# Score matmuls with 64 contraction rows read 96 rows, in a hybrid decoder layer on eight cores

## What was changed

Every plain `w` unit, and the plain `s` units before query tile 8, contract over rows 0 to 96 instead of 0 to 64. Rows 64 to 96 of `QB` hold zeros at the start of a sequence (a memset of VectorE for each sequence, step `qz`), and from tile 8 on the choice of blocks; rows 64 to 96 of `Kwa` hold zeros, copied from `QB` by two DMAs per sequence (`kz`). Mixer A's keys, which lay in `Kwa` rows 64 to 128, now lie with one half in `Ksl` rows 96 to 128 and the other in `Kwa` rows 96 to 128, so that filling `stA` takes two DMAs of 32 rows per key tile instead of one of 64. Plain `w` units from tile 8 on wait for the choice of blocks of their query tile, as only the masked ones did.

```diff
@@ attention (the plan)
-                if qt >= 8 and (own and kind in "sw" or kind == "s"):
+                if qt >= 8 and kind in "sw":
                     after.add(("tr", ("aug", g, qt)))
+                if kind == "w" and not own:
+                    after.add(("kz",))
+                if kind == "s" and not own:
+                    after.add(("eblk",))
@@ make (the plan)
+        self.task("sp", ("kz",), ("kz",), 0.1, [("pe", ("c1", 1, 1))], 1, 3.0)
+        self.task("dve", ("qz",), ("qz",), 0.6, [("act", 0, 10, 1)], 2)
@@ sp_step
+        elif k == "kz":
+            sp.wait_ge(s["p_dense"], s["p_dense"].at(sq, ("c1", 1, 1)))
+            sp.wait_ge(s["v_qz"], s["v_qz"].at(sq))
+            for g in range(2):
+                q.dma_start(out=self.Kwa[64:96, g, :], in_=self.QB[g][64:96].rearrange("p a b -> p (a b)")).then_inc(
+                    s["d_kz"].handle, s["d_kz"].mark(sq, by=16))
@@ sp_stage
-                q.dma_start(out=self.stA[qt % 2][64:128, j:j + 2, :],
-                            in_=self.Kwa[64:128, g, kt * 128:(kt + 1) * 128].unsqueeze(1).to_broadcast([64, 2, 128])).then_inc(
-                    d.handle, d.mark(sq, g, qt, by=16))
+                for h, src in ((0, self.Ksl), (1, self.Kwa)):
+                    q.dma_start(out=self.stA[qt % 2][64 + 32 * h:96 + 32 * h, j:j + 2, :],
+                                in_=src[96:128, g, kt * 128:(kt + 1) * 128].unsqueeze(1).to_broadcast([32, 2, 128])).then_inc(
+                        d.handle, d.mark(sq, g, qt, by=16))
@@ sp_rotated
-                for dst, src in ((self.Kwa[64 + 32 * h:96 + 32 * h, g, ts_], o[32 * g:32 * g + 32, :]),
+                for dst, src in (((self.Ksl, self.Kwa)[h][96:128, g, ts_], o[32 * g:32 * g + 32, :]),
@@ pe_scores
+                if qt >= 8:
+                    pe.wait_ge(s["v_tr"], s["v_tr"].at(sq, ("aug", g, qt)))
+                else:
+                    pe.wait_ge(s["v_qz"], s["v_qz"].at(sq))
                 if kind == "w":
-                    i = t.matmul(sb, self.Kwa[0:64, g, ks], self.QB[g][0:64, :, q0:q0 + 128], start=True, stop=True)
-                elif qt < 8:
-                    i = t.matmul(sb, self.Ksl[0:64, g, ks], self.QB[g][0:64, :, q0:q0 + 128], start=True, stop=True)
+                    pe.wait_ge(s["d_kz"], s["d_kz"].at(sq))
+                    i = t.matmul(sb, self.Kwa[0:96, g, ks], self.QB[g][0:96, :, q0:q0 + 128], start=True, stop=True)
                 else:
-                    pe.wait_ge(s["v_tr"], s["v_tr"].at(sq, ("aug", g, qt)))
                     pe.wait_ge(s["d_eblk"], s["d_eblk"].at(sq))
                     i = t.matmul(sb, self.Ksl[0:96, g, ks], self.QB[g][0:96, :, q0:q0 + 128], start=True, stop=True)
@@ dve_query_zeros (new; called once ahead of the steps, and by the step "qz" for the next sequence)
+        if sq > 0:
+            dve.wait_ge(s["p_score"], s["p_score"].at(sq - 1, len(self.plan.pairs) - 1))
+        for g in range(2):
+            i = v.memset(self.QB[g][64:96], 0.0)
+        i.then_inc(s["v_qz"].handle, s["v_qz"].mark(sq))
```

More of the change, by code:

```diff
@@ L989 @@
         "v_const", "v_step", "v_start", "v_cb", "v_gel", "v_h1", "v_t", "v_cva", "v_otok", "v_acc", "v_tmp",
-        "v_tr", "v_selb", "v_tm", "v_pre", "v_ln", "v_nrm", "v_row", "v_act",
+        "v_tr", "v_selb", "v_qz", "v_tm", "v_pre", "v_ln", "v_nrm", "v_row", "v_act",
         "g_step", "g_ro", "g_acc", "g_ot", "g_y", "g_std",
-        "d_const_sp", "d_const_pool", "d_w1k", "d_w1v", "d_wv", "d_wout", "d_wd", "d_eblk", "d_ln", "d_store",
+        "d_const_sp", "d_const_pool", "d_w1k", "d_w1v", "d_wv", "d_wout", "d_wd", "d_eblk", "d_kz", "d_ln", "d_store",
         "d_keep_w1k", "d_keep_w1v", "d_keep_wv", "d_keep_kc", "d_keep_vc", "d_mask",
@@ L1891, in dve_program @@
         for g in range(2):
-            v.memset(self.QB[g][64:96], 0.0)
             v.memset(self.cva[g][:], 0.0)
@@ L1895, in dve_program @@
         v.memset(self.kcmpV[0:64], 0.0).then_inc(s["v_const"].handle, s["v_const"].mark("all"))
+        self.dve_query_zeros(dve, 0)
         dve.wait_ge(s["d_const_sp"], s["d_const_sp"].at("all"))
@@ L1898, in dve_program, with dve_query_zeros @@
         self.walk(dve, self.dve_run, self.plan.table["dve"])
+    def dve_query_zeros(self, dve, sq):
+        s, v = self.sems, self.nc.vector
+        if sq > 0:
[3 more added lines that the diff above has]
+        i.then_inc(s["v_qz"].handle, s["v_qz"].mark(sq))
     def dve_step(self, dve):
@@ L1913, in dve_run @@
             self.dve_rope(dve, sq, *step[1:])
+        elif k == "qz":
+            if sq + 1 < self.nseq:
+                self.dve_query_zeros(dve, sq + 1)
         elif k == "cb":
```

## What the kernel has to compute

```python
# mixer A: 8 query heads, 2 key heads, window 128, rotary, sinks
oa = banded_attention(qa, ka, va, window=128, sinks)
# mixer B (NSA): compressed, selected (top 16 blocks of 64 keys), window 512
o_cmp, p_cmp = compressed_attention(qn, kcmp, vcmp)
idx   = select_blocks(p_cmp)
o_slc = selected_attention(rope(qn), rope(ksl), vsl, idx)
o_win = banded_attention(rope(qn), rope(kw), vw, window=512, None)
ob = gate0 * o_cmp + gate1 * o_slc + gate2 * o_win
y  = (sig(gm0) * (oa @ w_proj_a) + sig(gm1) * (ob @ w_proj_b)) @ w_out
h  = layer_norm(ALPHA * x + y)
x' = layer_norm(ALPHA * h + (silu(h @ w_gate) * (h @ w_up)) @ w_down)
```

## Baseline

| | before |
| --- | --- |
| timed runs | 4490.81 and 5139.87 us |
| the profiled execution's own time | 4483.8 us |
| its span on the slowest core (core 6) | 4482.8 us |
| spans of the eight cores | 4448.7 to 4482.8 us |
| mean granted TensorE clock of the cores | 0.976 to 0.982 |
| TensorE matmul busy | 4158.6 us, 93% |
| VectorE, ScalarE, GpSimd busy | 44%, 36%, 20% |
| TensorE in the chain that ended last | 78% |
| TensorE's waits for the exponential (value matmuls, L1778) | 39.6 us in 96 |
| TensorE's waits for the DMAs into `stA` and `stB` | 25.1 us in 7, 16.9 us in 7 |

### One profiled run, no edit

The page is one execution under the profiler, slowest core; times in us unless marked ns, Lnnn a source line. Parts: engine busy times, 40 slices in busy tenths (PEclk is TensorE's granted clock), DMA queues, the critical chain, the costliest instruction groups (busy, mean ns, idle before and its releaser), DMA issues.

```text
span 4482.8 us, 83210 instructions; the slowest of 8 cores (4448.7 to 4482.8 us)
## 1 busy us (share of the span) xinstructions
PE 4158.6 (93%) x27576; PEld 2046.2 (46%) x27576; DVE 1975.5 (44%) x4589; ACT 1634.2 (36%) x2117; POOL 886.0 (20%) x992
## 2 busy tenths in 40 slices
PE   5699999899979999999998999999998899999999
PEld 2344544344444454444444455444444444544444
DVE  2346644142544564423254555433234466443424
ACT  2356662101145566211115566520113456732010
POOL 3332212110223221100022322100012222210101
PEclk8899999999999999999998999999999999999999
DMA  9675437962544442543344444353243444334221
GB/s 165 151 160 136 112 88 189 215 152 76 149 114 119 134 112 76 192 107 104 91 140 115 126 126 120 99 172 104 91 115 117 131 131 116 95 114 164 99 78 68
DMA packets 388028, 555.98 MB, mean 124 GB/s; under 512 B 170080, under 2 KB 217440, under 8 KB 384928
## 3 DMA queue, kind: packets, MB, share of 16 engines
q1 hardware_dynamic: 353072, 491.98, 36.6%
q0 software_dynamic: 34544, 58.69, 9.0%
HBM read 450.83 MB, written 99.14 MB: 123 GB/s over the span
## 4 chain that ended last, share of the span: by engine, by line
PE 78%; DMA 7%; issue 4%; SPq 3%; DVE 3%; ACT 3%; POOL 1%; DVEq 0%; ACTq 0%; POOLq 0%
PE bpair L1614 39%; PE bpair L1662 14%; PE bpair L1778 5%; PE bpair L1648 5%; PE bpair L1640 5%; PE bpair L1755 3%; ACT pt L1804 3%; DMA wring<-wblk 2%; PE bpair L1743 2%; PE bpair L1749 2%; PE bpair L1621 1%; DMA wring<-wblk_b 1%; DMA stB<-Kwa 1%; PE bpair L1751 1%; PE bpair L1733 1%
## 5 line engine op out<-in xcount | busy, mean ns | idle before, releaser
L1614 PE MATMUL bpair<-xT,wring 128*128 128x512 bf16 x9344 | 2152.5, 384 | 129.0 <-DVE t L2024 39.3
L1614 PEld LDWEIGHTS bpair<-xT,wring 128*128 128x128 bf16 x9344 | 905.9, 99 | 1233.1 <-issue 225.9
L1804 ACT ACTIVATE pt<-bpair 128x1024 bf16<-128x1024 f32 x1012 | 1010.1, 1024 | 500.6 <-PE bpair L1743 117.4
L1872 ACT ACTIVATE t<-bpair 128x512 f32<-128x512 f32 x352 | 210.2, 597 | 1346.5 <-PE bpair L1614 1346.4
L1996 DVE TENSOR_TENSOR actv<-t,bpair 128x512 bf16<-128x512 f32 x352 | 241.7, 687 | 874.4 <-PE bpair L1614 874.4
L1662 PE MATMUL bpair<-Wd,actv 128*128 128x512 bf16 x2816 | 616.6, 379 | 0.9 <-DVE row L1965 0.9
L1778 PE MATMUL bpair<-V,pt 128*128 128x65 bf16 x7584 | 370.9, 195 | 63.1 <-ACT pt L1804 39.6
L1662 PEld LDWEIGHTS bpair<-Wd,actv 128*128 128x128 bf16 x2816 | 275.4, 98 | 333.5 <-issue 1.4
L1778 PEld LDWEIGHTS bpair<-V,pt 128*128 128x128 bf16 x7584 | 319.7, 98 | 230.6 <-issue 147.3
L1965 DVE SCALAR_TENSOR_TENSOR row<-row,bpair 128x512 f32<-128x512 f32 x256 | 175.2, 686 | 381.2 <-PE bpair L1662 265.8
L1956 DVE SCALAR_TENSOR_TENSOR t<-t,bpair 128x512 f32<-128x512 f32 x256 | 175.5, 686 | 367.7 <-PE bpair L1640 357.6
(11 more groups left out here) (125 smaller groups left out, 3005.3 us busy)
## 6 DMA issues: line engine op xcount, KB each, us to landing
wring<-wblk_b SPq DMA_DIRECT2D x828, 256.0 KB, 2.9
row<-x SPq DMA_DIRECT2D x64, 512.0 KB, 3.8
h_rows<-row SPq DMA_DIRECT2D x64, 512.0 KB, 3.7
row<-h_rows SPq DMA_DIRECT2D x64, 512.0 KB, 3.7
out<-row SPq DMA_DIRECT2D x64, 512.0 KB, 2.8
wring<-wblk POOLq DMA_DIRECT2D x92, 256.0 KB, 7.4
wblk_b<-wring SPq DMA_DIRECT2D x79, 256.0 KB, 5.5
Wd<-wd_b SPq DMA_DIRECT2D x6, 2816.0 KB, 15.6
```

Source lines behind the costliest of these rows:

```text
L1614: i = t.matmul(bank, w[0][:, c, :], self.xT[:, c, tc * 512:(tc + 1) * 512], start=c == 0, stop=c == 7)
L1804: a.activation(out=self.pt[self.slot(sq, i, n, 3)][:], in_=self.pair[i % 2][:], func=AF.Exp, scale=0.125).then_inc(s["a_exp"].handle, s["a ...
L1872: a.activation(out=self.tslot(sq, tj)[:, tc, :], in_=self.bank[self.plan.bank["gu", p, hc, tc, 0]], func=AF.Silu).then_inc(s["a_silu"].han ...
```

## Measured

Run time stayed within half a per cent, up by 0.34%.

| | before | after |
| --- | --- | --- |
| ratio of the times, 95% interval | 1 | 1.0034, 1.0023 to 1.0046 |
| lowest and median timed run | 4481.47 and 4490.81 us | 4497.95 and 4506.23 us |
| span of the slowest core, profiled | 4482.8 us (core 6) | 4500.3 us (core 1) |
| mean of the eight cores' spans | 4466.2 us | 4490.1 us |
| mean granted TensorE clock | 0.976 to 0.982 | 0.971 to 0.976 |

The kernel became 0.3% slower, 15 us, where 1.4% faster was forecast. Nearly half of the timed runs lie far above these, when the cores of one die or of both have a lower clock; the ratios leave them out. The two profiled cores differ, so core 1 is read in both kernels from here on: 4453.8 us before, 4500.3 us after.

A forecast was written before the change was run, and what follows sets the result against it. TensorE, busy 93% of the span, was taken as the bound. A 74 us saving, less 10 to 15 us lost at waits, gave 4422 us against 4484 to 4491 before, range 4375 to 4475 us.

The forecast's parts named there:

- A run of 64-row matmuls costs its neighbours 0.20 us: On TensorE, entering and leaving a run of 64-row matmuls costs about 0.10 us each; 96 rows cost no more than 128.
- The saving, 74 us less 10 to 15 us for waits: 368 runs x 0.20 us on TensorE, with 10 to 15 us lost at waits for exponentials or staging DMAs or adjoining runs.
- Twice the DMAs into the staging tile are small things off the path: Doubled DMAs into stA were taken as off the path; TensorE waited 25.1 us in all for stA before.
- Waiting for the choice of blocks matters only where blocks start, and dense work fills there: Later release of window units from tile 8 on matters only at four block starts a sequence, where dense work can fill.
- 20 us "either way": The remade plan of the kernel's work may shift waits by some 20 us in either direction.
- a way to the other side: Halved stA transfers and the wait for chosen blocks stall each of 128 query tiles 1 us: 4550 us, 1.4% slower.

The follow-up runs named there:

- the new order alone: Kernel after with its new order and waits, but 64-row matmuls, A keys in Kwa rows 64 to 128, single stA DMA, no zeros copy: ratio 1.0057.
- the small tasks without it: Kernel after without window units' wait for the choice of blocks, with 64-row matmuls and single stA DMA; QB memset and its waits stay: ratio 1.0004.

## Review

### Why the prediction was wrong

The main cause: the gain of 96 rows is real, but it is 1.0%, and the change brought two costs of its own, each near 0.6%, which the sum put at nothing. One is a second DMA per key tile into mixer A's staging tile `stA`; the other is the dependency of the plain window scores on the choice of blocks. Taken from before one at a time: 96 rows alone 0.990, the second DMA alone 1.0058, the new order with the dependency 1.0057. Their changes add up to 0.15% slower; 0.34% was measured for all together. What lies between is within the intervals of the parts.

The profiles of the eight cores show where the time went, one profiled execution for each kernel. "Lost to the clock" is an estimate: half of the time that TensorE spent outside its waits at a granted clock of 0.50.

| mean of the eight cores, us | span | TensorE's waits | lost to the clock | the rest |
| --- | --- | --- | --- | --- |
| before | 4466 | 304 | 63 | 4099 |
| 96 rows alone | 4421 | 318 | 61 | 4042 |
| the second DMA alone | 4489 | 312 | 82 | 4095 |
| the new order alone | 4491 | 314 | 76 | 4101 |
| after | 4490 | 357 | 84 | 4049 |

From before to after TensorE's own work fell by 50 us, its waits grew by 53 us and the clock cost 21 us more. Each of the two costs is in part waits and in part clock. The waits of after exceed what the three parts add by some 20 us; what makes them grow together stays open.

**A run of 64-row matmuls costs its neighbours 0.20 us: held.** In the traces the distances fell from 0.34 to 0.24 us ahead of such a pair and from 0.54 to 0.44 us behind it. Over all places of core 1 without a wait, 96 rows alone took 0.095 us off the entering (352 places) and 0.088 us off the leaving (321 places), 0.18 us together. The Trainium skill has a rule in "TensorEngine Tiling (Array Packing)", Tiling Modes: changing the tiling mode drains the array, and its list has row tiles of 128, 64 and 32. If 96 rows are in the mode of 128, the trace agrees, with about 0.10 us for each change of mode.

**The saving, 74 us less 10 to 15 us for waits: mis-sized.** The count held: the planned order of before has 92 runs of 64-row matmuls a sequence, 368 a core. 96 rows alone saved 45 us in the mean of the cores. The loss to waits was right: the mean of the eight cores grew by 14.5 us. What was too large is the 74 us itself. Saving and waits together are 60 us, an estimate of 0.16 us a run. The 0.20 us was read at one place in the stream and taken for all 368; 47 of the 368 exits on core 1 stood before a wait, where nothing is saved, and the mean of the others was below 0.10 us.

**Twice the DMAs into the staging tile are small things off the path: failed.** This step looked at the bytes and at the waits already there (25 us) and not at who issues. SyncE issues these DMAs one after the other. The groups of these issues before and after (min/median/max of one in ns, first and last start):

```profile
L1504 SPq DMA_DIRECT2D stA<-Kwa x248: 590/602/2213, 126.7 to 3902.7; - x124
```

```profile
L1517 SPq DMA_DIRECT2D stA<-Ksl x248: 585/632/1661, 128.1 to 3918.7; - x124
L1517 SPq DMA_DIRECT2D stA<-Kwa x248: 585/613/1512, 128.8 to 3919.4; - x124
```

248 more issues of 0.6 us are some 150 us of SyncE's time, and they fall in attention, where before SyncE's issues already took some 40 to 68 us of each 100 us on core 1. The chain that ended last, at the start of the third sequence's attention on core 1 (start, us, what), holds SyncE's issues in a row. Before, in part:

```profile
2365.10 0.60 SPq L1504
2365.74 0.98 SPq L1504
...
2370.16 11.36 DMA stB<-Kwa
```

and after:

```profile
2391.68 0.64 SPq L1517
2392.35 1.32 SPq L1517
2393.71 0.59 SPq L1517
2394.35 0.60 SPq L1517
...
2398.28 0.64 SPq L1528
2398.97 11.35 DMA stB<-Kwa
```

The four issues into `stA` after (L1517) are 3.15 us of the chain, the two before (L1504) 1.58 us. The transfer into `stB` is as long in both kernels; it only starts later. SyncE's first issue into `stA` of this sequence is 22.3 us later than before, and this transfer 28.8 us, so that 6.5 us were lost in the stretch between. The transfers into `stA` did not become dear: the median from issue to landing is 1.9 us for each half and was 2.4 us for the whole. SyncE's share of the chain, in the mean of the eight cores, went from 3.6% to 6.8% with the second DMA alone, and was 4.4% in the kernel after with a single DMA into `stA` against 8.9% with both. That it is the issue and not the few more packets (391,998 against 388,028) is argued from these rows and not shown; a run with the second DMA on another engine's queue was not made.

**Waiting for the choice of blocks matters only where blocks start, and dense work fills there: failed.** With that dependency alone the kernel lost 0.2 to 0.7%, and with it and the small tasks 0.57%; the small tasks without it cost 0.04%, which is nothing within the interval. The place was right and the price was not. On core 1 TensorE waits directly for the choice at the plain window scores for 9.6 us in 16 places, which is four a sequence, as forecast. The rest comes from the dense work that the plan moves. On core 1 the wait ahead of the products with `OT` for ScalarE's tanh of the gates went from 1.3 to 18 us, but at other lines the wait for it fell by 9, so 8 are new; waits for `OT` itself, which VectorE writes, grew by 8 us, and those of the value products for the exponential by 4. Why the planner's placement leaves the tanh no time was not looked into. The prediction allowed 20 us "either way" for a new plan and nothing in its sum; with this dependency it was a loss of some 26 us.

**The clock was left out of the sum.** Mean granted clock over the cores: 0.979 before, 0.980 with 96 rows alone, 0.975 with the second DMA alone, 0.976 with the new order alone, 0.973 after. By the estimate of the table the second DMA alone lost 19 us more to the clock than before, which is more than its waits grew (8 us), the new order alone 12 us and after 21 us. More waits did not always mean a lower clock: with 96 rows alone they grew by 14.5 us and the clock did not fall. In one stretch of after TensorE had waits of 1.18, 0.62 and 0.42 us close together, and from the third on the granted clock stood at 0.50. The Trainium skill says in "TensorE: Matmul & The Clock Gate", Part 1, that a gate sets the array's clock by how busy TensorE has lately been; the trace agrees with its 0.50 behind those waits. Which of the new waits lower the clock was not looked into.

The prediction named a way to the other side, 1 us of new stalls at each of the 128 query tiles from the `stA` transfers and the wait for the choice of blocks. It was right in both causes, but it was kept out of the sum. Waits did not come at every tile: those for `stA`, 7 before on core 1, were 14 after, up to 6.7 us long, and those for the choice 16.

### What to carry to other kernels

When a change pays for a saving on the busiest engine with more DMAs, count the issues on the queue that issues them (here 0.6 us each on SyncE), and look at the stretches in which that queue is fullest, not at the mean. A dependency added to a statically planned order is priced by what the planner moves because of it, so try it alone before bundling it. Of a saving spread over hundreds of places of 0.2 us in an engine that waits now and then, expect to keep part: here 60 of the 74 us estimated were there, and 45 reached the end. And read a cost from several cores and with the granted clock beside it: one core's waits overstated the mean (33 us against 14.5 with 96 rows alone), and by estimate the clock took 19 of the 22 us of the second DMA and 12 of the 25 us of the new order.

### What the runs showed of the hardware

A run of 64-row matmuls between 128-row matmuls cost about 0.10 us on entering and 0.09 us on leaving (means of 352 and 321 places on core 1); with 96 rows neither was paid. Issuing one small SBUF-to-SBUF DMA from SyncE took 0.60 to 0.63 us in the median, whether it moved 32 KB or 16 KB. Behind TensorE's waits of 1.18, 0.62 and 0.42 us close together the granted clock stood at 0.50 for a stretch, and eight matmuls of 512 columns took 3.57 us there instead of 1.89. Waits alone do not tell of it: 14.5 us more of them, spread over the kernel with 96 rows alone, left the mean granted clock at 0.980.
